# Token-major value tiles, decay levels spread between them, statistics moved back, and part of the modulation's rest on VectorE

**Trace summary.** One profiled execution on the slowest core, in us unless ns is written; L12 is line 12 of the kernel. 1 busy time (PEld: TensorE's weight loads), 2 busy tenths in 40 slices (PEclk: granted clock), 3 DMA queues, 4 the chain that ended last, 5 costly groups with the idle time before them and its releaser, 6 DMA issues.

```text
span 1005.8 us, 18390 instructions
## 1 busy us (share of the span) xinstructions
PE 983.5 (98%) x7187; PEld 915.0 (91%) x7187; DVE 560.2 (56%) x1041; ACT 434.9 (43%) x668; POOL 484.4 (48%) x337
## 2 busy tenths in 40 slices
PE   4999999999999999999999999999999999999998
PEld 3999999999788889999988899999999999888886
DVE  7507358964365652322325898777777777913002
ACT  4243264442676664222241455555555556611110
POOL 1475831222342322323243467888888887433231
PEclk9999999999999999999999999999999999999999
DMA  9977222213001114665672122233222231322231
GB/s 340 309 87 102 63 63 64 62 46 84 12 23 42 43 43 154 218 226 163 212 248 87 42 84 75 84 90 91 85 84 85 84 96 53 126 72 75 88 126 58
DMA packets 132066, 105.38 MB, mean 105 GB/s; under 512 B 6902, under 2 KB 112283, under 8 KB 131739
## 3 DMA queue, kind: packets, MB, share of 16 engines
q1 hardware_dynamic: 127112, 97.32, 32.5%
q0 software_dynamic: 1568, 3.15, 2.1%
q10 hardware_dynamic: 3315, 3.94, 1.1%
HBM read 99.91 MB, written 3.42 MB: 103 GB/s over the span
## 4 chain that ended last, share of the span: by engine, by line
PE 91%; DVE 3%; issue 2%; SPq 1%; POOL 1%; DMA 1%; ACT 1%; DVEq 0%; POOLq 0%; ACTq 0%
PE PJ L724 11%; PE PJ L729 10%; PE PJ L725 10%; PE PA L1246 6%; PE PA L1247 6%; PE PA L1248 6%; PE PA L1139 4%; PE PA L1140 4%; PE PA L1141 4%; PE PJ L1139 3%; PE PJ L1141 3%; PE PJ L1140 3%; PE PA L1048 2%; PE PJ L1031 2%; PE PA L862 2%
## 5 line engine op out<-in xcount | busy, mean ns | idle before, releaser
L554 POOL TENSOR_TENSOR wlo<-wraw,whi 128x1024 fp32r<-128x1024 f32 x66 | 165.8, 2513 | 340.4 <-ACT whi L1299 251.7
L724 PE MATMUL PJ<-h_hi,whi 128*128 128x320 f32 x640 | 196.4, 315 | 0.4 <-ACT qk_rs L1454 0.4
L725 PE MATMUL PJ<-h_lo,whi 128*128 128x320 f32 x640 | 192.7, 309 | 0.0
L729 PE MATMUL PJ<-h_hi,wlo 128*128 128x320 f32 x640 | 145.8, 309 | 0.0
L724 PEld LDWEIGHTS PJ<-h_hi,whi 128*128 128x128 f32 x640 | 120.2, 188 | 3.1 <-issue 1.4
L725 PEld LDWEIGHTS PJ<-h_lo,whi 128*128 128x128 f32 x640 | 120.3, 188 | 0.0
L1299 ACT ACTIVATE whi<-wraw 128x1024 fp32r<-128x1024 f32 x51 | 53.7, 1053 | 143.9 <-PE PJ L729 79.1
L729 PEld LDWEIGHTS PJ<-h_hi,wlo 128*128 128x128 f32 x640 | 107.0, 188 | 0.0
L1690 ACT ACTIVATE whi<-wraw 128x1024 fp32r<-128x1024 f32 x21 | 22.3, 1061 | 98.7 <-PE PA L1141 51.6
L681 POOL TENSOR_TENSOR behind<-behind_val,behind 128x512 fp32r<-128x512 f32 x40 | 52.1, 1301 | 19.0 <-ACT behind L1669 19.0
L1248 PE MATMUL PA<-h_hi,behind 128*128 128x320 f32 x192 | 59.3, 309 | 0.0
(11 more groups left out here) (439 smaller groups left out, 2774.7 us busy)
## 6 DMA issues: line engine op xcount, KB each, us to landing
wraw<-in_w_in_dram SPq DMA_DIRECT2D x82, 256.0 KB, 3.1
ada_rest<-in_w_ada_dram SPq DMA_DIRECT2D x32, 512.0 KB, 5.1
wraw<-in_w_up_dram SPq DMA_DIRECT2D x48, 256.0 KB, 3.5
wraw<-in_w_down_dram SPq DMA_DIRECT2D x42, 256.0 KB, 3.1
raw_even<-in_w_up_dram SPq DMA_DIRECT2D x40, 256.0 KB, 3.6
ada<-in_w_ada_dram SPq DMA_DIRECT2D x8, 1024.0 KB, 9.6
out_dram<-x ACTq DMA_DIRECT2D x10, 256.0 KB, 2.5
x_rows<-in_x_sample_dram SPq DMA_DIRECT2D x2, 1024.0 KB, 7.0
```

What stands on the lines that cost most here:

```text
L554: pool.tensor_tensor(wlo[:, slot, 0:k, :], wraw[:, slot, 0:k, :], whi[:, slot, 0:k, :].bitcast(F32), ALU.subtract).then_inc(lo_done, 1)
L724: pe.matmul(out, whi[:, slot, w0 + k, :], hi(k)[:, tok], start=start and k == k0, stop=False)
L725: pe.matmul(out, whi[:, slot, w0 + k, :], lo(k)[:, tok], start=False, stop=False)
L729: mm = pe.matmul(out, wlo[:, slot, w0 + k, :], hi(k)[:, tok], start=False, stop=stop and k == k1 - 1)
```

**Old kernel.**

| what | value |
|---|---|
| time, median of 3 runs | 1007.43 us (1007.32 to 1007.87) |
| the profiled execution's own time | 1007.67 us |
| its span | 1005.8 us |
| PE busy | 983.5 us, 98% |
| DVE busy | 560.2 us, 56% |
| POOL busy | 484.4 us, 48% |
| ACT busy | 434.9 us, 43% |
| PE's share of the chain that ended last | 91% |
| HBM traffic | 103 GB/s over the span |

**Task.**

```python
def block(x, cond, lp, ctx=None):
    sh1, sc1, gt1, sh2, sc2, gt2 = ada_mod(cond, w_ada, b_ada)      # silu(cond) @ w + b, 6 x 1024 columns
    h = rmsnorm(x, g_mix) * (1 + sc1) + sh1
    gq, gk, gv, gr, zf, zb, nq, nk, nv, m_gla, m_na = split_in(h @ w_in)
    la_f, la_b = ...                                                # log decays from zf, zb
    o_gla, s_f, s_b = gla_bidir(q, k, v, la_f, la_b, s0_f, s0_b)
    b_gla = (rmsnorm(o_gla, g_gla).reshape(B, T, GLA_V) * jax.nn.silu(gr)) @ w_gla_o
    qn, kn = rmsnorm(nq, g_qn), rmsnorm(nk, g_kn)
    o_na = na_latent_attention(qn, kn, vn, k_ctx, v_ctx, rpb)       # latent pass; ctx_attention in the context pass
    b_na = o_na.reshape(B, T, NA_W) @ w_na_o
    mix = (jax.nn.sigmoid(m_gla) * b_gla + jax.nn.sigmoid(m_na) * b_na) @ w_out
    x = x + gt1 * mix
    h2 = rmsnorm(x, g_ffn) * (1 + sc2) + sh2
    return x + gt2 * conv_ffn(h2, w_up, w_conv, b_conv, w_down), (kn, vn, s_f, s_b)
```

**Patch.** The four GLA value tiles and the four attention value tiles are computed token-major: activations are the 128x128 stationary operand and 512 weight columns the moving one, and no transposes follow. Rows of the attention values that follow the other token order, and those that straddle two blocks, are rearranged by DMA, the former through DRAM. Three decay levels stand in groups inside the second value group, and five inside the ten remaining tiles (`fill`). The statistics of queries and keys stand between blocks of the last of these tiles, the fourth in the attention. Of each eighth of the modulation's rest DVE sums six of eight blocks of 128 inputs, and TensorE does two and adds DVE's sum over partitions by a picking matrix; the eighth is finished in the next merge tile.

```diff
 C_GLA = 1
-C_NA = C_GLA + 12
-C_MG = C_NA + 12
+C_VALUES = C_GLA + 6
+N_VALUES = 8
+C_FILL = C_VALUES + N_VALUES
+N_FILL = 10
+C_MG = C_FILL + N_FILL
...
-NV_AHEAD = 6
+GV_BANK = [("PA", 0), ("PA", 1), ("PA", 2), ("PA", 3), ("PJ", 2)]
+NV_BANK = [("PJ", 0), ("PJ", 1), ("PJ", 3), ("PJ", 2), ("PA", 2)]
+VALUE_LEVELS = {at: (n, g) for n, first in enumerate((12, 51, 90)) for g, at in enumerate((first, first + 9, first + 18))}
+LEVEL_BLOCK = {n: 6 + 10 * (n - 3) for n in range(3, 8)}
+KEY_BLOCK, STATE_BLOCK, OUT_BLOCK = 55, 60, 66
+STATS_BLOCK = [72, 75, 78]
 N_ASIDE = 4
+N_SUMMED = 3
+SUM_STEPS = 4 * N_SUMMED
 GATE_K = [(0, 0, 3), (0, 3, 5), (0, 5, 8), (1, 0, 4), (1, 4, 8)]
...
+            def value_chunk(n, q, col):
+                sp.wait_ge(lo_done, n - 1)
+                for k in range(2):
+                    sp.dma_start(wide(wraw[:, n % 2, :, :])[:, k, :], w_in_v[:, 2 * q + k, col:col + 512]).then_inc(raw_in[n % 2], 16)
+            chunk(0, 0, w_in_v, 3 * P, 3)
+            for n in (5, 6):
+                chunk(n % 2, 0, w_in_v, n * P + 384, n - 1)
+            for q in range(4):
+                value_chunk(C_VALUES + q, q, 512)
+            for q in range(4):
+                value_chunk(C_VALUES + 4 + q, q, IN_NA + 1024)
+            for n in range(C_FILL, C_FILL + 2):
+                chunk(n % 2, 0, w_in_v, (n - C_FILL) * P + 1280, n - 1)
+            sp.wait_ge(nvt_cp, NT)
+            sp.dma_start(value_dram.rearrange("(t p) n -> p t n", p=P), nv_rows[:, :, :]).then_inc(between_in, 16)
+            sp.wait_ge(between_in, 16)
+            for r in range(ROWS):
+                sp.dma_start(nv_tok[r:r + ROWS * (GC - 1) + 1:ROWS, 0:4, :],
+                             value_dram[r * GRID_W:(r + 1) * GRID_W].rearrange("(g c) n -> c g n", g=4)).then_inc(between_in, 16)
             with sp.Fori(0, 4) as i:
-                chunk(0, 0, w_in_v, i * 256 + 384, i * 2 + 3)
-                chunk(1, 0, w_in_v, i * 256 + 512, i * 2 + 4)
-            chunk(0, 0, w_in_v, 11 * P, 11)
-            with sp.Fori(0, 10) as i:
-                chunk(1, 0, w_in_v, i * 256 + IN_NA, i * 2 + C_NA - 1)
-                chunk(0, 0, w_in_v, i * 256 + (IN_NA + 128), i * 2 + C_NA)
+                chunk(1, 0, w_in_v, i * P + (IN_NA + 512), i * 2 + C_FILL + 1)
+                chunk(0, 0, w_in_v, i * P + IN_NA, i * 2 + C_FILL + 2)
...
-                    sp.wait_ge(ada2_used, j * 2 + (h + 1))
-                    for a in (2 * h, 2 * h + 1):
-                        ada_rest_piece(a, j * 512 + (ADA_FIRST + 4) * P)
+                for a in range(4):
+                    if a < N_SUMMED:
+                        sp.wait_ge(sum_step, j * SUM_STEPS + 4 * (a + 1))
+                    else:
+                        sp.wait_ge(ada2_used, j + 1)
+                    ada_rest_piece(a, j * 512 + (ADA_FIRST + 4) * P)
...
-            def v_rows():
-                pe.wait_ge(tile_freed, 9)
-                pe.wait_ge(la_abs, 4)
-                pe.wait_ge(la_min, 4)
-                for t in range(NT):
-                    if t == 4:
-                        pe.wait_ge(lv_cp, 1)
-                    for f in range(4):
-                        tr = pe.transpose(level_bank(t % 4)[:, f * P:(f + 1) * P], U[:, 4 + f, t * P:(t + 1) * P], ident[:, :])
-                    tr.then_inc(vt_ps, 1)
...
+            def token_major(out, act_hi_, act_lo_, k, t, w_hi, w_lo, start, stop):
+                tok = slice(t * P, (t + 1) * P)
+                pe.matmul(out, act_hi_[:, k, tok], w_hi, start=start, stop=False)
+                pe.matmul(out, act_hi_[:, k, tok], w_lo, start=False, stop=False)
+                return pe.matmul(out, act_lo_[:, k, tok], w_hi, start=False, stop=stop)
+            def value_tiles(first, bank, freed, tile_ps, between):
+                done = 0
+                for q in range(4):
+                    n = first + q
+                    pe.wait_ge(lo_done, n + 1)
+                    w_hi, w_lo = wide(whi[:, n % 2, :, :]), wide(wlo[:, n % 2, :, :])
+                    for t in range(NT):
+                        if q == 0:
+                            freed(t)
+                        for k in range(2):
+                            mm = token_major(psum(*bank[t]), h_hi, h_lo, 2 * q + k, t, w_hi[:, k, :], w_lo[:, k, :],
+                                             q == 0 and k == 0, q == 3 and k == 1)
+                            if q == 3 and k == 1 and t < NT - 1:
+                                mm.then_inc(tile_ps, 1)
+                            if t == NT - 1 and k == 1:
+                                mm.then_inc(values_ps, 1)
+                            done += 3
+                            if done in between:
+                                level(*between[done])
...
+            value_tiles(C_VALUES, GV_BANK, gla_bank_free, vt_ps, {})
+            value_tiles(C_VALUES + 4, NV_BANK, nv_bank_free, vt_ps, VALUE_LEVELS)
...
+            def fill(b0, b1):
+                for b in range(b0, b1):
+                    i, k = b // NK, b % NK
+                    n = C_FILL + i
+                    if k == 0:
+                        if i < 2:
+                            pe.wait_ge(nvt_cp, 2 * i + 2)
+                        else:
+                            pe.wait_ge(tile_freed, tiles_to(n - 2))
+                    project(n % 2, n + 1 if k == 0 else None, hh, hl, PJ, i % 2, k0=k, k1=k + 1, start=k == 0,
+                            stop=k == NK - 1, done=tile_ready if k == NK - 1 else None)
+            at_block = 0
+            for n in range(3, N_LEVEL):
+                fill(at_block, LEVEL_BLOCK[n])
+                level(n, 0)
+                level(n, 1)
+                at_block = LEVEL_BLOCK[n] + 2
+                fill(at_block - 2, at_block)
+                level(n, 2)
+            fill(at_block, KEY_BLOCK)
+            key_rows()
+            fill(KEY_BLOCK, STATE_BLOCK)
...
-            def values_turned(n):
-                for f in range(4):
-                    tr = pe.transpose(value_bank(n)[:, f * P:(f + 1) * P], nvraw[:, f, NV_TILES[n]:NV_TILES[n] + P], ident[:, :])
-                tr.then_inc(nvt_ps, 1)
...
+            scores(0)
+            gate_part(0)
+            qk_stats(3)
+            scores(1)
+            gate_part(1)
+            pe.wait_ge(sq_ln, 4)
+            probabilities(0)
+            gla_stats(0)
+            values(0)
...
-            def rest(at, h):
-                for a in (2 * h, 2 * h + 1):
+            def rest(at):
+                for a in range(N_SUMMED, 4):
                     pe.wait_ge(ada_in[a], at(16, 32 + 16))
                     for k in (2 * a, 2 * a + 1):
                         for g in range(4):
-                            mm = pe.matmul(PA[32 * g:32 * g + 32, 1024:1024 + P], cond_rest[:, k, :],
-                                           ada_rest[:, a, k % 2, g * P:(g + 1) * P], start=k == 0, stop=k == NK - 1)
+                            pe.matmul(PA[32 * g:32 * g + 32, 1024:1024 + P], cond_rest[:, k, :],
+                                      ada_rest[:, a, k % 2, g * P:(g + 1) * P], start=k == 2 * N_SUMMED, stop=False)
+                pe.wait_ge(sum_step, at(SUM_STEPS, SUM_STEPS))
+                for v in range(2):
+                    for g in range(4):
+                        mm = pe.matmul(PA[32 * g:32 * g + 32, 1024:1024 + P], rest_pick[:, v, :],
+                                       rest_sum[:, v, g * P:(g + 1) * P], start=False, stop=v == 1)
                 mm.then_inc(ada2_used, 1)
-            def merge(at, first=False):
-                if not first:
...
+            project(1, C_POST + 1, hh, hl, PJ, 0, k1=3, stop=False)
+            values(19)
+            project(1, None, hh, hl, PJ, 0, k0=3, start=False, done=mna_ps)
+            pe.wait_ge(og_lod, 4)
+            pe.wait_ge(pt_cp, 20)
+            gla_branch(lambda m, c: c)
+            pe.wait_ge(on_lo, 4)
+            attended(0, 4)
+            pe.wait_ge(cond_again, 5)
+            pe.wait_ge(ko_cp, 1)
+            rest(lambda m, c: c)
+            def merge(at):
+                pe.wait_ge(sn_set, at(1, 0))
+                project(1, at(2, C_POST + 1), hh, hl, PJ, 0, done=mna_ps)
+                columns(at)
+                pe.wait_ge(t1_set, at(1, 0))
+                gla_branch(at)
+                pe.wait_ge(ada2_rows, at(1, 0))
+                rest(at)
+                pe.wait_ge(ada2_cp, at(1, 0))
+                pe.wait_ge(t2_set, at(1, 0))
+                attended(0, 4)
...
+            def weighted(at):
+                for a in range(N_SUMMED):
+                    dve.wait_ge(ada_in[a], at(16, 32 + 16))
+                    for k in (2 * a, 2 * a + 1):
+                        for v in range(2):
+                            scale, out = cond2[:, k, v:v + 1], rest_sum[:, v, :]
+                            if k == 0:
+                                dve.tensor_scalar(out, ada_rest[:, a, k % 2, :], scale, None, ALU.mult).then_inc(sum_step, 1)
```

(206 more changed lines are left out.)

220 lines of the change are left out of this document (87 added, 133 removed).

**After the run.** New time over old: 1.0074, so slower.

| what | before | after |
|---|---|---|
| time, median | 1007.65 us | 1015.62 us |
| ratio after to before, 95% interval | | 1.0074 (1.0061 to 1.0086) |
| span of the profiled execution | 1005.8 us | 1014.0 us |
| PE busy | 983.5 us | 978.2 us |
| DVE busy | 560.2 us | 626.5 us |

The account below looks back on a forecast made before the run. The prediction took TensorE to bound the kernel in all three changed stretches: 1007.4 - 17.9 removed + 5 given back is about 994.5, set to 993.5 us because the 512-column pace is an upper bound; range 987 to 1003.

Parts of the forecast that it names:

- 17.9 us of TensorE's work: All three changed stretches: TensorE work and small waits removed, 17.9 us together, coming off the end of the time.
- the term of 5 us: Given back: 3 us in the second merge tile, 1 us later, 1 us for late weights of the third fill tile.
- Transposes gone, 6.0 us: Two groups of value columns: their 20 and 32 transposes go, saving 6.0 us at the pace of 24 in 2.77 us.
- Token-major values, 3.4 us: Value tiles: four take 27.2 us token-major instead of 28.9, 1.7 less, and twice over 3.4 us.
- Half of the small matmuls of the modulation's rest gone, 7.5 us: Eight merge tiles: 16 small matmuls instead of 32 in each, half of 1.89 us eight times, 7.5 us saved.
- Small waits that later statistics would save, 1 us: Statistics: placing them later may give back 1 us of small waits.
- VectorE's sums "3 us in the second tile and 1 us later": Merge tiles: twelve added VectorE operations, 8 us per tile, lose 3 us in the second tile and 1 us later.
- The weights of the third of the ten remaining projected tiles, 1 us late: Third fill tile: the values' round trip through memory holds SyncE, so its weights may come 1 us late.
- VectorE at 1.41 us per sum throughout: Merge tiles: 17 us of sums per tile, tile about 23 us, about 1040 us in all; chance of slower overall 0.09.

**Why the prediction was wrong.**

The prediction took 17.9 us of TensorE's work off the end, gave 5 us back, and came to 993.5 us with 87% for a faster kernel. The measured 1015.62 us is 8.0 us above the kernel before. The main cause is in the term of 5 us: what the change makes TensorE wait for, with the half clock behind two of the waits, costs about 17.5 us (in the merge stage 4.7 us more than before although 6.7 were saved, so 11.4; 4.6 at the attention's start; 1.5 at a level). Cutting its work into more pieces costs 5.5 us more. That is 23.0 us given back where 5 were priced, against 16.6 saved in place of 17.9. With two of the three largest waits taken away and the third halved the kernel took 1003.64 us, 4.1 less than before.

- Transposes gone, 6.0 us: right. They took 2.10 and 3.91 us before and there are none now.
- Token-major values, 3.4 us: over-stated. The tile was taken as 7.22 us, which holds the 0.2 us that a switch from a decay level costs; tiles in a row take 7.04. Eight of those are 56.3 us, and 240 matmuls of 512 columns at the measured 0.2267 us are 54.4, so 1.9 us.
- Half of the small matmuls of the modulation's rest gone, 7.5 us: nearly right. The 1.89 us became 1.05, 6.7 us over eight tiles.
- Small waits that later statistics would save, 1 us: about 2. The three groups of statistics ahead of the attention took 5.7 us against 6.9, and the last products with the states 0.8 us less.
- VectorE's sums "3 us in the second tile and 1 us later": this step failed, in place and size. The twelve sums cost 8.8 us per tile, close to the 8 assumed, and VectorE is not the limit of the changed tile. But the first tile was left out: its sums begin when the pieces land and take 11.8 us, two of them 2.9 and 2.8 us beside GpSimd's weight splits, so TensorE waited 4.0 us there and then ran about 3 us at half the clock. How much of that wait is the late start and how much the meeting with GpSimd is open. With the first tile's rest on TensorE alone the kernel took 1010.93 us, 4.7 less. And in the other seven tiles TensorE waits 0.8 us each, 5.5 us, for the modulation of the tile before, which VectorE finishes only after the sum of the present tile. With these two swapped the kernel took 1012.53 us, 3.1 less. A merge tile kept its pitch, 16.37 against 16.38 us, where 15.4 was forecast. With the whole merge stage as before the kernel took 1009.91 us, 5.7 less, of which 4.5 lie in the merge stage itself.
- The attention's start was not in the prediction. The statistics now stand in the last projected tile, so this tile ends right before the attention's first scores, where it ended 22 us ahead of them before; GpSimd's program has the split of weights that the tile releases ahead of the first bias table, and VectorE waited 12.9 us for that table. TensorE stood 2.4 us and ran behind it at a granted clock of 0.50. With the table first the kernel took 1011.11 us, 4.5 less.
- The spread levels were not in the sum either. Eight decay levels took 19.5 us in eight pieces and 21.7 in nineteen, the streams of that stage 3.3 us more (2.4 of them beside the levels, most of the rest beside the statistics), and one wait for a masked copy 1.5. With 15 more switches the kernel took 5.4 us more, 0.36 us each. The price could be read in the trace before: a projected tile took 7.22 us behind a level against 7.04 in a row.
- The weights of the third of the ten remaining projected tiles, 1 us late: they were not; no such wait is in the trace.

The way in which the prediction let the time end on the other side, VectorE at 1.41 us per sum throughout, did not happen: the mean was 851 ns and the median 744. But four of the 80 took 2.8 to 2.9 us, each beside a weight split on GpSimd, and two of these four stood in the first tile, where TensorE waited for them. The Trainium skill ("GPSIMD Engine Reference", section "Specifications") says that GpSimd's SBUF interfaces are shared with VectorE, with contention where an instruction has two SBUF inputs; by that page such sums are slow beside GpSimd, and the trace agrees.

The swap in the seven tiles, the earlier table and the first tile on TensorE together gave 1003.64 us, 12.0 less than the change and 4.1 less than before. So the three waits turn a gain into the measured loss. The down projection took 1.6 us longer, and 1.1 of these come and go between executions: in this profile one weight split by GpSimd took 6.4 us there, and in four others with the same code in that stage, where no split took over 2.9, it was 1.1 us shorter. What is left there, and 0.7 us at the start, stays open.

**What to carry to other kernels.**

Where work moves from the busy engine to an idle one, look for the first use, whose inputs come late, and for what the idle engine's program order now puts ahead of results that the busy engine waits for: the load, 8.8 us in a 16.4 us tile, was harmless in seven tiles of eight, and the order was not. Look also for what runs beside that first use: here two sums that met GpSimd's splits took 4.2 us longer, as much as TensorE waited. When a tile of the busy engine moves next to the stage that follows, list what its end releases on every other engine, in program order. And count the switches: spreading short matmuls through a long stream to hide waits costs something at each, here 0.36 us.

**What the runs showed of the hardware.**

- A switch from the stream of fp32r matmuls with 128 rows to fp32 ones with 64 and back costs 0.36 to 0.4 us: the first matmul of a stream takes 0.43 us in the chain against 0.23 for the next (512 columns), and a piece of a level 0.65 against 0.49.
- Back to back, fp32r matmuls that each bring their own weights start 226.7 ns apart with 512 columns and 146.7 with 320, at the full granted clock in both kernels. The Trainium skill ("TensorE: Matmul & The Clock Gate", section "Back-to-back issue gap") gives N / 2.4 + 2.5 ns for isolated matmuls, which is 215.8 and 135.8, and about 131 ns at 512 columns for a stream of weight loads and matmuls; the measured gaps are 11 ns above the first and far above the second, and the measurement decides.
- TensorE's waits of 2.4 us before the second scores and of 4.0 us in the first merge tile were each followed, in the changed kernel's profile, by about 3 us at a granted clock of 0.50. In two other profiles, with the first merge tile by TensorE alone and with the merge stage as before, the same 2.4 us wait stood and the clock stayed at 1.00, which made the attention 1.3 us shorter. The 4.0 us wait was followed by the half clock in all four profiles that have it, for about twice as long in two of them.
- A 128x512 fp32 sum with both tensors in SBUF takes 0.74 us on VectorE alone and 2.8 to 2.9 us beside a weight split on GpSimd that takes 2.4 us or more (all four sums of the changed kernel that took over 0.8). In the kernel before, a 640-wide subtraction took 0.83 us alone and 1.90 beside a split. Two sums that only overlapped the start of a split took 0.75 and 0.74 us.
